# Expert rows gathered by token and summed in four column tiles, with token rows in PSUM for the dot products

### Which function is being tuned?

```
def peer_ffn(h, wq, sub_keys, u_tab, v_tab):
    ...
    idx = jnp.take_along_axis(cand_i, pick, axis=-1).reshape(n, PEER_HEADS * PEER_TOPK)
    gate = jax.nn.softmax(top_s, axis=-1).reshape(n, PEER_HEADS * PEER_TOPK)
    ...
    def expert_block(args):
        xk, ik, gk = args
        act = jax.nn.gelu(jnp.einsum('nd,ned->ne', xk, u_tab[ik]).astype(jnp.float32), approximate=False)
        return jnp.einsum('ne,ned->nd', (gk * act).astype(v_tab.dtype), v_tab[ik])
```

### What does the change do?

The gathers of `peer_v` take the 128 experts of one token instead of one slot of 128 tokens, so that the experts lie in the partitions. The lists of indices are transposed on TensorE and copied to `IDT`, and the weights of a tile are transposed to `WT`. Four gathers make a round: four tokens that lie 32 apart. Each goes through its own stationary of 128 x 32, in which one column holds the token's weights and the others are zero, and lands in its own 32 PSUM partitions. VectorE no longer accumulates rows of `peer_v`. For five of the eight tiles (the first tile of the first three units, both of the last) ScalarE copies the token rows to PSUM at step 5, and the dot products from step 8 on read them there.

```diff
--- before.py
+++ after.py
...
+NDR = 4
...
+COPY_AT = 5
+FROM_PSUM = 8
...
-        ps = [ctx.enter_context(nc.psum_tensor(f"bank{i}", [P, GBLK], F32)) for i in range(8)]
+        ps2 = [ctx.enter_context(nc.psum_tensor(f"banks{2 * i}{2 * i + 1}", [P, 2 * GBLK], F32))[:, :] for i in range(4)]
+        ps = [ps2[i // 2][:, (i % 2) * GBLK:(i % 2 + 1) * GBLK] for i in range(8)]
...
-        DG = [AR.room(P) for _ in range(NDG)]
+        DR = AR.room(NDR, 4, QUAD)
+        DG = [DR.rearrange("p e j c -> p (e j c)")[:, e * NB:(e + 1) * NB] for e in range(NDG)]
+        WT = AR.room(P)
...
+                            vec.wait_ge(pe2dve, 1).then_inc(pe2dve, -1)
+                            vec.tensor_copy(u.IDT[i], ps[2][:, 0:P]).then_inc(dve_own, 1)
...
+                            pe_.transpose(ps[2][:, 0:P], PICKS.IDX, ident).then_inc(pe2dve, 1)
...
-                        b.every = ON_DVE_ALONE if last and len(phase) == 1 else ON_DVE
+                        continue
+                    if b.sample:
+                        b.hp = None
+                    elif last:
+                        b.hp = ps2[1 + b.part]
+                    else:
+                        b.hp = ps2[3] if len(phase) == 1 else None
...
-                if which == "u" or on_dve(b, n):
+                if which == "u":
...
+            token = lambda n: n % 4 * QUAD + n // 4
...
+                    if which == "u" or b.sample:
+                        rows_of = b.index[:, n:n + 1]
+                    else:
+                        rows_of = b.by_token[:, token(n):token(n) + 1]
                     pool_.indirect_dma_start(G_[g % GR][0:b.parts, :], None, tables[0 if which == "u" else 1],
-                                             bass.IndirectOffsetOnAxis(ap=b.index[:, n:n + 1], axis=0)).then_inc(gathered[g % GR], 16)
+                                             bass.IndirectOffsetOnAxis(ap=rows_of, axis=0)).then_inc(gathered[g % GR], 16)
...
-                        vec.tensor_tensor_reduce(row, row, b.h, 1.0, 0.0, ALU.mult, ALU.add, b.AV[0:b.parts, n:n + 1]).then_inc(freed_by_dve, 1)
+                        if n == FROM_PSUM and b.hp is not None:
+                            vec.wait_ge(tokens_in_psum, 1).then_inc(tokens_in_psum, -1)
+                        h = b.hp if n >= FROM_PSUM and b.hp is not None else b.h
+                        vec.tensor_tensor_reduce(row, row, h, 1.0, 0.0, ALU.mult, ALU.add, b.AV[0:b.parts, n:n + 1]).then_inc(freed_by_dve, 1)
...
+                        if not b.sample and b.clears:
+                            vec.wait_ge(freed_by_pe, b.previous.last_by_pe)
+                            vec.memset(DR, 0.0).then_inc(dve_own, 1)
...
-                    if which == "v" and n in b.on_dve:
-                        g = b.of_row[n]
-                        vec.wait_ge(gathered[g % GR], landed(g))
-                        if n == b.on_dve[0]:
-                            i_ = vec.tensor_scalar(ACC, G_[g % GR], b.AV[:, n:n + 1], None, ALU.mult)
-                        else:
-                            i_ = vec.scalar_tensor_tensor(ACC, G_[g % GR], b.AV[:, n:n + 1], ACC, ALU.mult, ALU.add)
-                        i_.then_inc(freed_by_dve, 1)
-                        vec.wait_ge(freed_by_dve, owners[g][1])
...
+                    if which == "u" and n == COPY_AT and b.hp is not None:
+                        if not last and b.turn > 0:
+                            act_.wait_ge(flushed, b.turn)
+                        for i in range(2):
+                            i_ = act_.copy(b.hp[:, i * GBLK:(i + 1) * GBLK], b.h[:, i * GBLK:(i + 1) * GBLK])
+                        i_.then_inc(tokens_in_psum, 1)
...
+                        if not b.sample and n == 3:
+                            act_.wait_ge(weights_turned, 1).then_inc(weights_turned, -1)
+                            act_.copy(WT, ps[6][:, 0:P]).then_inc(act_own, 1)
...
+                        while not b.sample and n >= 3 and b.diagonals < min(QUAD, n // 4 + 2):
+                            r = b.diagonals
+                            if r >= NDR:
+                                act_.wait_ge(freed_by_pe, owners[b.of_row[4 * (r - NDR) + 3]][1])
+                            entry = DR[:, r % NDR, :, :]
+                            by_quad = WT.rearrange("p (j r) -> p j r", j=4)
+                            act_.copy(entry[:, :, (r - NDR) % QUAD], cst("strict_upper")[:, 0:1].broadcast_to([P, 4]))
+                            act_.copy(entry[:, :, r], by_quad[:, :, r]).then_inc(diag_ready, 1)
...
+                    if which == "v" and not b.sample:
+                        if t == 2:
+                            pe_.wait_ge(gated, 1).then_inc(gated, -1)
+                            if b.turn > 0:
+                                pe_.wait_ge(flushed, b.turn)
+                            pe_.transpose(ps[6][:, 0:P], b.AV, ident).then_inc(weights_turned, 1)
+                        turned = [r for r in range(QUAD) if min(4 * r + 3 + LAG, b.n - 1) == t]
+                        for r in turned:
+                            pe_.wait_ge(diag_ready, 1).then_inc(diag_ready, -1)
+                            for j in range(4):
+                                g = b.of_row[4 * r + j]
+                                pe_.wait_ge(gathered[g % GR], landed(g))
+                            for i in range(2):
+                                for j in range(4):
+                                    last = pe_.matmul(ps[6 + i][j * QUAD:(j + 1) * QUAD, :], DR[:, r % NDR, j, :],
+                                                      G_[b.of_row[4 * r + j] % GR][:, i * GBLK:(i + 1) * GBLK], start=(r == 0), stop=(r == QUAD - 1))
+                                    if i == 1:
+                                        last.then_inc(freed_by_pe, 1)
...
```

More of the change, by code:

```diff
@@ L151, with __init__ @@
 class Batch:
-    def __init__(self, layer, n, parts, h, index, gate, mark, rows, x, sample):
+    def __init__(self, layer, n, parts, h, index, by_token, gate, mark, rows, x, sample):
         self.l, self.n, self.parts, self.h, self.index, self.gate, self.mark = layer, n, parts, h, index, gate, mark
+        self.by_token = by_token
         self.rows, self.x, self.sample = rows, x, sample
@@ L160 @@
 NDG = 8
+NDR = 4
 LEAD = 4
 LAG = 2
-ON_DVE = 4
+QUAD = P // 4
 W_IN = 3592
-ON_DVE_ALONE = 2
-FIRST_ON_DVE = 8
 FLUSH_AFTER = 3
-def on_dve(b, n):
-    return not b.sample and n >= FIRST_ON_DVE and n % b.every == b.every - 1
+COPY_AT = 5
+FROM_PSUM = 8
 def build(nc, ins, outs):
@@ L201, in build @@
         gated = sem("gated")
+        weights_turned = sem("weights_turned")
         diag_ready = sem("diag_ready")
         flushed = sem("flushed")
+        tokens_in_psum = sem("tokens_in_psum")
         added = sem("added")
@@ L237, in build @@
         PICKS, PICKS_S = Picks(PH), Picks(1)
+        IDT = [AR.room(P).bitcast(I32) for _ in range(3)]
         H2 = [AR.room(D) for _ in range(2)]
@@ L296, in modulation_rows, with choose @@
             return MODD[l][NB, lo:hi].partition_broadcast(P)
-        def choose(l, r, lists, T, sc, index, gt, to_act, from_act):
+        def choose(l, r, lists, T, sc, index, gt, to_act, from_act, to_pe=None):
             TV, TI, TF, BV, BI, AF, BF, AI, IDX, SSP = T.TV, T.TI, T.TF, T.BV, T.BI, T.AF, T.BF, T.AI, T.IDX, T.SS
@@ L367, in choose @@
             vec.wait_ge(dve_own, 1).then_inc(dve_own, -1)
+            if to_pe is not None:
+                vec.sem_inc(to_pe, 1)
             vec.tensor_copy(index[0:r], IDX[0:r])
@@ L1799, in dve @@
                     else:
-                        steps = choose(u.l, P, PH, PICKS, SC[i], IDI[u.sets + i], GT[u.sets + i], dve2act, act2dve)
+                        steps = choose(u.l, P, PH, PICKS, SC[i], IDI[u.sets + i], GT[u.sets + i], dve2act, act2dve, dve2pe)
                     for t in range(ticks):
@@ L1807, in dve @@
                         if t == after and not u.sample:
+                            vec.wait_ge(pe2dve, 1).then_inc(pe2dve, -1)
+                            vec.tensor_copy(u.IDT[i], ps[2][:, 0:P]).then_inc(dve_own, 1)
+                            vec.wait_ge(dve_own, 1).then_inc(dve_own, -1)
                             vec.sem_inc(chosen, 1)
@@ L1829, in pe @@
                             last.then_inc(pe2act, 1)
+                        if t == CHOOSE_YIELDS and not u.sample:
+                            pe_.wait_ge(dve2pe, 1).then_inc(dve2pe, -1)
+                            pe_.transpose(ps[2][:, 0:P], PICKS.IDX, ident).then_inc(pe2dve, 1)
                         yield
@@ L2433, in experts @@
                 b.AV = AV[b.turn % 2]
+            for k, b in enumerate(batches):
+                b.previous = batches[k - 1] if k > 0 else None
+                b.clears = not b.sample and k > 0 and b.previous.sample
             for step, (which, b, n) in enumerate(walked):
                 (b.of_dot if which == "u" else b.of_row)[n] = at + step
-                if which == "u" or on_dve(b, n):
```

(48 more changed lines are left out.)

### What does the profiler show before the change?

How to read it: one execution, slowest core, us unless ns; L and a number is a source line. 1 busy time by engine, 2 the same in 40 slices (tenths; PEclk the granted TensorE clock), 3 DMA queues, 4 the chain that set the end, 5 groups by cost and what they waited for, 6 DMA issues and landing times. The chain is left out here.

```text
span 4612.5 us, 41301 instructions
## 1 busy us (share of the span) xinstructions
PE 3304.8 (72%) x11510; PEld 1835.1 (40%) x11510; DVE 2879.6 (62%) x5807; ACT 852.5 (18%) x2007; POOL 2617.6 (57%) x2244
## 2 busy tenths in 40 slices
PE   6945868847397789565787966787888424667776
PEld 2523553325154554352455425444554211222421
DVE  1236355638857639787774687876638887774353
ACT  1123110011242122113221221142112101011110
POOL 0026300037777657687775666767646687666574
PEclk8965978868599899787998988889999756789896
DMA  5524345469899989899998889999979899999995
GB/s 209 175 86 138 115 128 177 162 180 365 326 333 346 345 318 346 329 394 341 369 374 323 306 315 380 365 352 333 361 274 328 282 326 367 385 402 393 329 364 158
DMA packets 557822, 1372.35 MB, mean 298 GB/s; under 512 B 67034, under 2 KB 258787, under 8 KB 556396
## 3 DMA queue, kind: packets, MB, share of 16 engines
q0 software_dynamic: 306176, 1107.44, 65.2%
q1 hardware_dynamic: 232988, 245.48, 16.0%
q10 hardware_dynamic: 18432, 16.79, 1.1%
HBM read 1357.75 MB, written 11.95 MB: 297 GB/s over the span
## 5 line engine op out<-in xcount | busy, mean ns | idle before, releaser
L2460 POOL DMA_INDIRECT arena<-in_peer_u_dram,arena x1056 | 1296.0, 1227 | 855.1 <-POOLq L2455 468.7
L2568 PE MATMUL bank<-arena 128*128 128x512 f32 (+1 forms) x3144 | 1547.2, 639 | 240.9 <-PEq L2565 117.5
L2460 POOL DMA_INDIRECT arena<-in_peer_v_dram,arena x1056 | 1173.2, 1111 | 726.2 <-PE bank L2568 411.4
L2514 DVE CUSTOM_DVE_ANT_0 arena<-arena 128x1024 f32<-128x1024 f32 (+1 forms) x1056 | 1266.8, 1223 | 446.8 <-DMA arena<-in_peer_u_dram,arena 420.0
L2568 PEld LDWEIGHTS bank<-arena 128*128 128x128 f32 (+1 forms) x3144 | 592.4, 197 | 1040.7 <-issue 831.0
L2530 DVE SCALAR_TENSOR_TENSOR arena<-arena 128x1024 f32<-128x1024 f32 x262 | 336.3, 1284 | 249.1 <-DMA arena<-in_peer_v_dram,arena 232.7
L2551 ACT ACTIVATE arena<-arena 128x128 f32<-128x128 f32 (+1 forms) x786 | 289.2, 394 | 1094.6 <-PE bank L2568 755.8
L2187 POOL DMA_INDIRECT arena<-in_cache_sb_k_dram,arena x64 | 84.2, 1316 | 331.1 <-POOLq L2180 304.2
L817 PE MATMUL bank<-arena 128*128 128x256 f32 (+1 forms) x1024 | 239.5, 394 | 15.1 <-PEq L807 15.1
L817 PEld LDWEIGHTS bank<-arena 128*128 128x128 f32 x1024 | 198.9, 197 | 56.8 <-issue 28.0
L644 PE MATMUL bank<-arena 128*9 128x512 f32 x384 | 186.5, 644 | 27.8 <-PEq L642 14.9
(11 more groups left out here) (347 smaller groups left out, 3717.7 us busy)
## 6 DMA issues: line engine op xcount, KB each, us to landing
arena<-in_w_in_dram SPq DMA_DIRECT2D x52, 1024.0 KB, 12.9
arena<-in_w_ada_dram SPq DMA_DIRECT2D x24, 2048.0 KB, 9.7
arena<-in_w_out_dram SPq DMA_DIRECT2D x24, 1024.0 KB, 13.8
arena<-in_peer_wq_dram SPq DMA_DIRECT2D x24, 1024.0 KB, 16.4
arena<-in_peer_u_dram,arena POOLq DMA_INDIRECT x1056, 6.8
arena<-in_peer_v_dram,arena POOLq DMA_INDIRECT x1056, 6.2
arena<-in_cache_sb_k_dram SPq DMA_DIRECT2D x128, 128.0 KB, 3.9
arena<-in_cache_sb_v_dram SPq DMA_DIRECT2D x128, 128.0 KB, 4.9
```

The lines of the kernel that those rows point to most:

```text
L2460: pool_.indirect_dma_start(G_[g % GR][0:b.parts, :], None, tables[0 if which == "u" else 1], bass.IndirectOffsetOnAxis(ap=b.index[:, n:n + ...
L2514: vec.tensor_tensor_reduce(row, row, b.h, 1.0, 0.0, ALU.mult, ALU.add, b.AV[0:b.parts, n:n + 1]).then_inc(freed_by_dve, 1)
L2568: last = pe_.matmul(ps[6 + i][0:b.rows, :], DG[owners[g][1] % NDG][0:b.parts, 0:b.rows], G_[g % GR][0:b.parts, i * GBLK:(i + 1) * GBLK], s ...
```

### How long did it take before?

| | before |
|---|---|
| median time | 4604.56 us |
| span of the profiled execution | 4612.5 us |
| TensorE matmul busy | 3304.8 us (72%) |
| VectorE busy | 2879.6 us (62%) |
| ScalarE busy | 852.5 us (18%) |
| GpSimd busy | 2617.6 us (57%) |
| gathers (software queue) | 1107.44 MB, 65.2% of 16 DMA engines |
| other loads (q1) | 245.48 MB, 16.0% |
| mean DMA rate over the span | 298 GB/s |

### What happened to the run time?

The kernel now needs 1.8% more time.

The changed kernel takes 4699.4 us (median, 4679.77 to 4704.51) against 4607.54 us before: a ratio of 1.0182, with a 95% interval of 1.0154 to 1.0209. It is slower by 1.8%. The profiled execution has a span of 4697.2 us.

A forecast was written before the change was run, and what follows sets the result against it. The prediction took gathers held back by buffers to bound the kernel from 938 us on, with DMA soon taking over. It summed 4605 - 245 - 60 + 100 = 4400 us, between 4230 and 4570 us, with chance 0.82 for faster.

The forecast's parts named there:

- What bounds the kernel: From 938 us to the end: 2112 gathers set the pace, 1.7 us each; buffers hold them back; DMA room to 386 GB/s.
- The column tiles run side by side: peer_v weighted sum on TensorE: four gathers cost what one did, about 0.5 us each; some 1,000 us of matmul time go.
- The strongest way to a slower kernel: v-only stretches: column tiles do not overlap, 270 more gathers at 2.0 us bind TensorE; near 4850 us; chance of slower 0.13.
- Half of the waits come back, -245 us: GpSimd's waits for weighted-sum matmuls (432 us) and VectorE's share (56 us): half of 488 us saved, as DMA soon takes over.
- Longer holds cost +100 us together with the turn of a tile: Gather ring of 12 buffers: a round's first gather is freed only with the fourth; with the tile's turn, +100 us.
- the turn of a tile: At each tile's turn: an added transposition and copy, counted within the +100 us, with no size of its own.
- The PSUM copy of the token rows is worth 60 us: peer_u gathers: VectorE's dot products hold GpSimd up; PSUM rows help about 600 gathers, at most 170 us, counted -60.

The follow-up runs named there:

- four and four and the early round: The changed kernel with peer_v and peer_u gathers going four and four in mixed stretches, each round at its fourth gather's step: 4406.44 us, ratio 0.9568 to before.
- four and four alone: The changed kernel with peer_v and peer_u steps going four and four where they alternate, round's place unchanged: 4581.03 us, ratio 0.9942 to before.

### Why was the prediction wrong?

**Main cause.** The change was forecast to bring the kernel from 4605 to 4400 us, and it took 4699.4 us, 1.8% more than before. The cause is how long a gather's buffer is held where gathers of peer_v and peer_u alternate. TensorE sums peer_v rows in rounds of four gathers and releases the four buffers after the round. With dot-product gathers between them, the four are issued over seven slots of a ring of twelve, then land, and in the changed program the round also stands four steps late. The first buffer was held for 24 to 26 us in the median, where a gather's buffer had been held for 13 to 17 us before and GpSimd could come round to it after 12 x 1.24 = 14.9 us. The four mixed stretches grew from 1713 to 1983 us, +270 us. With four gathers of each kind in turn and the round placed at the step of its fourth gather, all else as in the change, the hold was 15 us in three of the four (21 us in the last), the mixed stretches took 1643 us and the kernel 4406 us. With each token summed and released by itself in these stretches, in the same order of gathers, a buffer was held for 13 to 15 us and the kernel took 4446 us. With ten buffers in place of twelve the kernel took 5085 us, in one run.

**What bounds the kernel: right.** The prediction said that gathers set the pace and that buffers hold them back. That was so before and is more so after: GpSimd's waits for TensorE in front of the peer_v gathers went from 411 to 709 us. DMA came close to its limit only in places: 400 GB/s with peer_u alone, but 296 GB/s in the second mixed stretch.

**The column tiles run side by side: right.** The strongest way to a slower kernel was put as tiles that do not overlap, with 4850 us. They overlap. At the full granted clock a round of sixteen instructions took 1.92 us in the median, where sixteen full-width ones of the kernel before, which follow each other at 0.43 us at that clock, take 6.9 us:

```profile
3200.42 1.92 PE L2623 MATMUL banks<-arena 128*32 128x512 f32 x16
3212.20 2.40 PE L2623 MATMUL banks<-arena 128*32 128x512 f32 x16 [3.87 <-DMA arena<-in_peer_v_dram,arena]
```

The second of these rounds straddles a fall of the clock to half. The 1024 tokens of the prompt's eight tiles cost 751 us, 0.73 us each, against an estimate of 0.5 us. The Trainium skill, "TensorEngine Tiling (Array Packing)", section "Theoretical Speedup", gives up to 4x for a small dimension of at most 32; the trace agrees, with 6.9 / 1.92 = 3.6. So the kernel became slower, but not by the way that the prediction had named as its strongest rival.

**Half of the waits come back, -245 us: wrong, and the first failed step.** The prediction counted 488 us of GpSimd's waits for TensorE and VectorE and expected half of them back. It took the waits as the cost of matmul time, so that a cheaper matmul would shorten them. That holds where peer_v goes alone, with rows by token next to each other: the hold is 13.9 to 14.4 us, within the ring, the waits for TensorE fell from 149 to 83 us and these stretches gave back 147 us. In the mixed stretches the waits rose from 227 to 627 us. A wait for a buffer lasts until its release, and the release had moved from each gather to each fourth. Half was too much even without that: with four and four and the early round, the waits for TensorE in all eight stretches with peer_v were 264 us, against 376 us before the change.

**Longer holds cost +100 us together with the turn of a tile: the right mechanism, mis-sized.** The prediction named the mechanism, but put a size on it from "the small slack of 12 buffers" without counting slots. A count was possible: six slots from the first issue to the fourth are 6 x 1.24 = 7.4 us, landing took 6.2 us in the median before the change, and a round 2.0 us by the prediction's own price. That makes 15.6 us against 14.9 us, so that no slack was left even by these prices. With what the changed kernel measured, 6.4 us to landing and some 3 us for a round, it is 16.8 us, a stall of about 2 us for each of 128 rounds in the best case, 240 us. One round read from the trace, with a small stall inside it, held its first buffer for 18.3 us. The late place of the round in TensorE's program, between the mixers' steps, and the stalls themselves, which stretch the issue of the four gathers from 7.4 to 12 to 13 us, bring the median to 25 us. With the late place alone taken away the kernel was 4699 - 4495 = 205 us faster by the medians (193 us by the ratios to before), with four and four alone 118 us (111 us), with both 293 us (283 us). The mixed stretches took 270 us more than before; with the short hold they take 1643 us, 70 us less than before, so the long hold cost up to 340 us there, where the prediction had 100 us for it and for the turn of a tile together. What the turn of a tile costs by itself was not measured.

**The PSUM copy of the token rows is worth 60 us: the right direction, too large.** The prediction read the excess of the mean gather of peer_u over its median (1227 against 942 ns) as VectorE holding GpSimd up, and counted 60 us of it as won. The mean fell to 1017 ns. With the copies left out it was 1170 ns and the kernel took 4723.55 us, so the copies are worth 24 us (39 us by the ratios to before). Where peer_u goes alone the copies took 160 us from GpSimd's busy time, close to the 170 us that the prediction had as its upper bound, but its waits until VectorE frees a buffer grew by 169 us. VectorE itself was waiting for rows: the second of these stretches ran at 380 GB/s before the change and at 400 GB/s after it. So GpSimd ran ahead until no buffer was free. The prediction had cut its gain for DMA's sake, but not far enough.

**The granted clock: not the main cause.** TensorE became less busy and its mean clock fell from 0.835 to 0.732. Rounds wholly at the full granted clock took 1.92 us in the median, those wholly at half of it 3.64 us. That is 1.7 us of the 24 to 26 us hold; the mixers' instructions that stand before a round get slower too, and their part was not separated. The variant with gathers four and four and the early round has a clock of 0.753 and is 293 us faster than the change. How many microseconds a full clock would give was not measured.

### What carries over to other kernels?

Before making an engine take its inputs in groups, count for how many slots of the buffer ring the first input of a group is held: slots until the last is issued, landing, the work, and where the work stands in the program. The sum has to be below the ring's period, and this has to be counted for each order in which transfers are issued; a grouping that fits where one kind of transfer goes alone may not fit where two alternate. When a consumer is made cheaper and the producer's waits for it grow, look at the moment of release and not at busy time.

### What did the runs show of the hardware that was not expected?

Fp32 matmuls of 128 x 32 by 512 columns in four column tiles overlap well even as they load four different stationaries and read four different moving tiles: a round of sixteen instructions took 1.92 us in the median at the full granted clock and 3.64 us at half of it, where sixteen full-width ones take 6.9 us at the full clock. A VectorE operand in PSUM instead of SBUF left VectorE's own time as it was (1217 ns against 1225 ns) and took 153 ns off the mean peer_u gather that GpSimd issues, with 600 of the 1056 dot products changed.
